# Causal attention split by blocks of 128 queries, half-width work on the last two key blocks, narrow masks

## What was changed

The two cores of a sequence now divide the queries by blocks of 128. A slot is two blocks, each with its own halo of 2 columns: 2 x 130 = 260 columns. The first block of slot s is block 4s or 4s+1, the second 4s+2 or 4s+3. For key blocks 4s+2 and 4s+3 the matmuls, exponentials and weights cover columns 130 to 259 alone (in the first attention ScalarE and VectorE do so only where both slots of the step are at such a block). Each mask matmul covers only the columns that its mask touches, and one set of masks serves all slots. Everything that works on a slot's columns has 260 instead of 258; the halo rows of the output projection are 16 instead of 8; the convolution's taps run over 258 columns instead of 256.

```diff
-CH = 258
+CH = 260
+HC = 130
...
-CHUNKS = ([0, 2, 5, 7], [1, 3, 4, 6])
+BLOCKS = ([0, 3, 4, 7, 8, 11, 12, 15], [1, 2, 5, 6, 9, 10, 13, 14])
...
-NMS = 10
-NMM = 12
+NMS = 5
+NMM = 5
+MSB_COLS = [(0, 2), (0, 130), (0, 132), (130, 260), (130, 260)]
+MML_COLS = [(0, 66), (0, 130), (130, 196), (130, 260), (0, 66)]
...
 def msb_idx(s, kb):
-    off = kb - (NKB[s] - 5)
-    return None if off < 0 else 5 * (s // 2) + off
+    off = kb - (4 * s - 1)
+    return None if off < 0 else off
 
 
 def mml_idx(s, kb):
-    off = kb - (NKB[s] - 4)
-    return None if off < 0 else 4 * (2 if s == 0 else s // 2) + off
+    off = kb - 4 * s
+    if off < 0:
+        return None
+    return 4 if s == 0 and off == 0 else off
+
+
+def c_lo(s, kb):
+    return HC if kb >= 4 * s + 2 else 0
...
@@ own columns of the normed x (CSo, the rotary table, in the same way)
             dve.wait_ge(s_nrm, 8 if n == 0 else 32)
             if n > 0:
-                dve.tensor_scalar(xO[:, n, :, 0:2], xT[:, :, 512 * n - 2:512 * n], lo, None, ALU.mult).then_inc(s_lo, 1)
+                dve.tensor_scalar(xO[:, n, :, 0:HC], xT[:, :, o - 2:o + 128], lo, None, ALU.mult).then_inc(s_lo, 1)
             else:
                 dve.memset(xO[:, n, :, 0:2], 0.0).then_inc(s_lo, 1)
-            dve.tensor_scalar(xO[:, n, :, 2:CH], xT[:, :, 512 * n:512 * n + 256], lo, None, ALU.mult).then_inc(s_lo, 1)
-            dve.wait_ge(s_lo, 2 * n + 2)
-            dve.scalar_tensor_tensor(xO[:, n, :, 0:2], xT[:, :, 512 * n + 254:512 * n + 256], u, xO[:, n, :, 0:2], ALU.mult, ALU.add)
-            dve.scalar_tensor_tensor(xO[:, n, :, 2:CH], xT[:, :, 512 * n + 256:512 * n + 512], u, xO[:, n, :, 2:CH], ALU.mult, ALU.add).then_inc(s_sel, 1)
+                dve.tensor_scalar(xO[:, n, :, 2:HC], xT[:, :, 0:128], lo, None, ALU.mult).then_inc(s_lo, 1)
+            dve.tensor_scalar(xO[:, n, :, HC:CH], xT[:, :, o + 382:o + 512], lo, None, ALU.mult).then_inc(s_lo, 1)
+            dve.wait_ge(s_lo, 2 * n + 3)
+            dve.scalar_tensor_tensor(xO[:, n, :, 0:HC], xT[:, :, o + 126:o + 256], u, xO[:, n, :, 0:HC], ALU.mult, ALU.add)
+            dve.scalar_tensor_tensor(xO[:, n, :, HC:CH], xT[:, :, o + 254:o + 384], u, xO[:, n, :, HC:CH], ALU.mult, ALU.add).then_inc(s_sel, 1)
...
@@ first attention, PE
+    def both_lo(t):
+        return min(c_lo(s, kb) for s, kb in pair_of(t))
...
-                mi = msb_idx(s, kb)
-                r = mm(PS(c, 0, CH), kT[h % 2][:, kb * 128:(kb + 1) * 128], qT[h % 2][:, s, 0:CH], start=True, stop=(mi is None))
+                mi, lo = msb_idx(s, kb), c_lo(s, kb)
+                r = mm(PS(c, lo, CH), kT[h % 2][:, kb * 128:(kb + 1) * 128], qT[h % 2][:, s, lo:CH], start=True, stop=(mi is None))
                 if mi is not None:
-                    r = mm(PS(c, 0, CH), cbf[:, IDB, :], msk[:, mi, 0:CH], start=False, stop=True)
+                    m0, m1 = MSB_COLS[mi]
+                    r = mm(PS(c, m0, m1), cbf[:, IDB, :], msk[:, mi, m0:m1], start=False, stop=True)
...
-                    r = mm(PS(2 + c, 0, CH), cbf[:, NCOM, :], SPt[t % 2][:, c, :], start=False, stop=True, skip_group_check=True)
+                    lo = c_lo(s, kb)
+                    r = mm(PS(2 + c, lo, CH), cbf[:, NCOM, :], SPt[t % 2][:, c, lo:CH], start=False, stop=True, skip_group_check=True)
...
-                r = mm(PS(2 + c, 0, CH), cbf[:, NTRI, :], SPt[t % 2][:, c, :], start=(kb == NKB[s] - 1), stop=True, skip_group_check=True)
+                lo = c_lo(s, kb)
+                r = mm(PS(2 + c, lo, CH), cbf[:, NTRI, :], SPt[t % 2][:, c, lo:CH], start=(kb == NKB[s] - 1), stop=True, skip_group_check=True)
...
-                r = mm(PS(4 + c, 0, CH), vv[h // 2 % 2][:, kb, (h % 2) * 128:(h % 2 + 1) * 128], Am[t % 2][:, c, :],
-                       start=first, stop=(kb == 0))
+                lo = c_lo(s, kb)
+                r = mm(PS(4 + c, lo, CH), vv[h // 2 % 2][:, kb, (h % 2) * 128:(h % 2 + 1) * 128], Am[t % 2][:, c, lo:CH],
+                       start=first, stop=(kb == 0), skip_group_check=True)
...
@@ first attention, ACT and DVE
-                act.activation(EZ[t % 3][:], psA[:, 0:2, 0:CH], AF.Exp).then_inc(s_ez, 1)
+                act.activation(EZ[t % 3][:, :, lo:CH], psA[:, 0:2, lo:CH], AF.Exp).then_inc(s_ez, 1)
...
-                act.activation(EC[:], psA[:, 2:4, 0:CH], AF.Exp).then_inc(s_ec, 1)
+                lo = both_lo(t - 1)
+                act.activation(EC[:, :, lo:CH], psA[:, 2:4, lo:CH], AF.Exp).then_inc(s_ec, 1)
...
-                act.activation(SPt[t % 2][:], EZ[t % 3][:], AF.Ln, bias=1.0).then_inc(s_spl, 1)
+                lo = both_lo(t)
+                act.activation(SPt[t % 2][:, :, lo:CH], EZ[t % 3][:, :, lo:CH], AF.Ln, bias=1.0).then_inc(s_spl, 1)
...
-                dve.tensor_tensor(Am[i % 2][:], EZ[i % 3][:], EC[:], ALU.mult).then_inc(s_am, 1)
+                lo = both_lo(i)
+                dve.tensor_tensor(Am[i % 2][:, :, lo:CH], EZ[i % 3][:, :, lo:CH], EC[:, :, lo:CH], ALU.mult).then_inc(s_am, 1)
...
@@ second attention, PE
-                    mi = mml_idx(s, kb)
-                    mm(PS(b, 0, CH), kn[i][:, kb * 128:(kb + 1) * 128], qn[i][:, s, 0:CH], start=True, stop=False)
-                    r = mm(PS(b, 0, CH), krT[:, kb * 128:(kb + 1) * 128], qr[i][:, s, 0:CH], start=False, stop=(mi is None))
+                    mi, lo = mml_idx(s, kb), c_lo(s, kb)
+                    mm(PS(b, lo, CH), kn[i][:, kb * 128:(kb + 1) * 128], qn[i][:, s, lo:CH], start=True, stop=False)
+                    r = mm(PS(b, lo, CH), krT[:, kb * 128:(kb + 1) * 128], qr[i][:, s, lo:CH], start=False, stop=(mi is None))
                     if mi is not None:
-                        r = mm(PS(b, 0, CH), cbf[:, IDB, :], mskm[:, mi, 0:CH], start=False, stop=True)
+                        m0, m1 = MML_COLS[mi]
+                        r = mm(PS(b, m0, m1), cbf[:, IDB, :], mskm[:, mi, m0:m1], start=False, stop=True)
                 r.then_inc(s_s, 1)
             q = t - 2
             if q >= 0:
                         pe.wait_ge(s_rl, c)
                 for e in range(2):
                     kb = 2 * j + e
-                    mm(PS(4 + c % 2, 0, CH), vm[h // 4][:, kb, (h % 4) * 128:(h % 4 + 1) * 128], Pm[q % 3][:, e, :],
+                    lo = c_lo(s, kb)
+                    mm(PS(4 + c % 2, lo, CH), vm[h // 4][:, kb, (h % 4) * 128:(h % 4 + 1) * 128], Pm[q % 3][:, e, lo:CH],
                        start=(kb == 0), stop=(kb == NKB[s] - 1))
                 for e in range(2):
                     kb = 2 * j + e
-                    r = mm(PS(6, 0, CH), cbf[:, ONES, :], Pm[q % 3][:, e, :], start=(kb == 0), stop=(kb == NKB[s] - 1))
+                    lo = c_lo(s, kb)
+                    r = mm(PS(6, lo, CH), cbf[:, ONES, :], Pm[q % 3][:, e, lo:CH], start=(kb == 0), stop=(kb == NKB[s] - 1))
...
@@ second attention, ACT
-                act.activation(Pm[t % 3][:], psA[:, b:b + 2, 0:CH], AF.Exp, scale=SC_ML).then_inc(s_p, 1)
+                h, s, j, c = mslot(t)
+                lo = c_lo(s, 2 * j)
+                act.activation(Pm[t % 3][:, :, lo:CH], psA[:, b:b + 2, lo:CH], AF.Exp, scale=SC_ML).then_inc(s_p, 1)
...
@@ halo rows of the output projection, taps of the convolution
-        return 8 if ORDER[i] == 8 else 128
+        return 16 if ORDER[i] == 8 else 128
...
-    h2T = AR.alloc("h2T", [128, 16, 4, CHP], BF16)
+    h2T = AR.alloc("h2T", [128, 16, 4, CH], BF16)
...
-                act.activation(A0[hh][:, :, 0:CH], PST(4 * hh)[:, :, 0:CH], AF.Identity, scale=gp[:, CW2 + col:CW2 + col + 1],
+                act.activation(A0[hh][:], PST(4 * hh)[:, :, 0:CH], AF.Identity, scale=gp[:, CW2 + col:CW2 + col + 1],
...
-                dve.scalar_tensor_tensor(A1[hh][:], U[:, :, 1:257], gp[:, CW1 + col:CW1 + col + 1], A0[hh][:, :, 2:CH],
+                dve.scalar_tensor_tensor(A1[hh][:], U[:, :, 1:CH - 1], gp[:, CW1 + col:CW1 + col + 1], A0[hh][:, :, 2:CH],
...
-            dve.tensor_tensor(G[:, ct, :].rearrange("p (a b) -> p a b", b=256), Gg[:], Y[1][:], ALU.mult).then_inc(s_G, 1)
+            dve.tensor_tensor(G[:, ct, :].rearrange("p (s e c) -> p s e c", e=2, c=128), halves(Gg), halves(Y[1]), ALU.mult).then_inc(s_G, 1)
...
-def _mask_pair(chunk, kb, real):
-    col = np.arange(CH)
-    qpos = np.where(col < 2, 256 * chunk - 2 + col, 256 * chunk + col - 2)
-    valid = (qpos >= 0) if real else np.ones(CH, bool)
-    kpos = 128 * kb + np.arange(128)
-    m1 = kpos[:, None] >= qpos[None, :]
-    m2 = ((kpos[:, None] // 64) > (qpos[None, :] // 64)) & valid[None, :]
-    return np.where(m1, NEG, 0.0), np.where(m2, NEG, 0.0)
+def _query_positions(r, slot):
+    first = [128 * b for b in BLOCKS[r][2 * slot:2 * slot + 2]]
+    return np.concatenate([np.arange(f - 2, f + 128) for f in first])
...
+def halves(tile):      # the two blocks of 128 in each slot, without the two columns between them
+    return bass.AP(tile, 0, [[4 * (CH - 2), 128], [CH - 2, 4], [HC, 2], [1, 128]])
```

(101 more changed lines are left out.)

## The computation

```python
def reference(x, ...):                      # x: (4, 2048, 2048) float32
    h = rmsnorm(x, g_attn_pre)
    q_sb, k_sb, v_sb, c_q, c_kv, k_rope = split(h @ w_in)
    # stick-breaking attention, 8 heads x 128, query t sees keys s < t:
    #   z = q.k / sqrt(128); a[t,s] = sigmoid(z[t,s]) * prod_{s<j<t} (1 - sigmoid(z[t,j])); o = a @ v
    o_sb = stick_breaking_attention(q_sb, k_sb, v_sb)
    # multi-head latent attention, 8 heads, low-rank q (512) and kv (256), shared rotary key of 64;
    # softmax over the keys with s // 64 <= t // 64
    q = rmsnorm(c_q) @ w_uq;  kv = rmsnorm(c_kv) @ w_ukv
    o_mla = mla_attention(q_nope, rope(q_rope), k_nope, rope(k_rope), v)
    x = x + rmsnorm(concat(rmsnorm(o_sb), rmsnorm(o_mla)) @ w_o, g_attn_post)
    h = rmsnorm(x, g_ffn_pre)
    u = causal_depthwise_conv(h @ w_up, conv_w, conv_b)     # width 3, 11264 channels
    gate, val = split(u)
    return x + rmsnorm((gelu(gate) * val) @ w_down, g_ffn_post)
```

## The kernel as it stood

| | before |
|---|---|
| median of 3 runs (lowest to highest) | 1945.46 us (1937.48 to 1945.57) |
| span of the profiled execution, slowest core | 1950.5 us (cores: 1935.5 to 1950.5) |
| TensorE matmul (PE) busy | 1840.9 us (94%), 13752 matmuls |
| TensorE weight loads (PEld) busy | 1319.9 us (68%) |
| VectorE (DVE) busy | 793.9 us (41%) |
| ScalarE (ACT) busy | 749.5 us (38%) |
| chain that ended last, by engine | PE 84%, DMA 6%, ACT 3%, DVE 3%, issue 3% |

### One profiled run, no edit

How to read it: one execution, slowest core, us unless ns; L and a number is a source line. 1 busy time by engine, 2 the same in 40 slices (tenths; PEclk the granted TensorE clock), 3 DMA queues, 4 the chain that set the end, 5 groups by cost and what they waited for, 6 DMA issues and landing times.

```text
span 1950.5 us, 36686 instructions; the slowest of 8 cores (1935.5 to 1950.5 us)
## 1 busy us (share of the span) xinstructions
PE 1840.9 (94%) x13752; PEld 1319.9 (68%) x13752; DVE 793.9 (41%) x1100; ACT 749.5 (38%) x1241; POOL 106.9 (5%) x203
## 2 busy tenths in 40 slices
PE   3899999999998999989989999999999999999995
PEld 1557777777765677754458888888888886444442
DVE  5762344444446433326554444444444442101023
ACT  2532666666686555545652222222222221101010
POOL 0000000000000000000000000000000001000000
PEclk8999999999999999999999999999999999999998
DMA  9741212111123710034455454545454466755567
GB/s 221 219 69 33 34 23 37 20 34 23 23 43 60 112 32 15 1 89 114 132 130 80 67 86 66 84 69 82 71 78 75 75 100 121 119 84 76 76 142 182
DMA packets 42122, 155.84 MB, mean 80 GB/s; under 512 B 4696, under 2 KB 6104, under 8 KB 39512
## 3 DMA queue, kind: packets, MB, share of 16 engines
q0 software_dynamic: 30128, 106.44, 35.2%
q1 hardware_dynamic: 11824, 47.05, 8.0%
HBM read 233.69 MB, written 16.78 MB: 128 GB/s over the span
## 4 chain that ended last, share of the span: by engine, by line
PE 84%; DMA 6%; ACT 3%; DVE 3%; issue 3%; SPq 0%; ACTq 0%; DVEq 0%; POOL 0%; POOLq 0%
PE psA L1391 16%; PE psB L1391 16%; PE psB L1531 6%; PE psA L1531 6%; PE psB L735 5%; PE psB L740 4%; DMA xoA<-x1s 3%; PE psB L737 2%; PE psA L1188 2%; PE psA L1190 2%; PE psA L812 2%; PE psA L793 2%; PE psA L1027 2%; PE psB L1043 2%; PE psA L1028 2%
## 5 line engine op out<-in xcount | busy, mean ns | idle before, releaser
L1391 PE MATMUL psA<-h2T,wu 128*128 128x258 bf16 x2752 | 309.7, 273 | 0.7 <-DVE Y L1426 0.7
L1391 PE MATMUL psB<-h2T,wu 128*128 128x258 bf16 x2752 | 309.7, 273 | 0.0
L1391 PEld LDWEIGHTS psA<-h2T,wu 128*128 128x128 bf16 x2752 | 269.2, 98 | 34.4 <-issue 1.0
L1391 PEld LDWEIGHTS psB<-h2T,wu 128*128 128x128 bf16 x2752 | 269.3, 98 | 33.4
L902 DVE TENSOR_TENSOR Am<-EZ,EC 128x516 bf16<-128x516 f32 x160 | 111.4, 696 | 208.1 <-ACT EC L866 207.9
L1402 ACT ACTIVATE A<-psB,gp_s 128x1032 f32<-128x1032 f32 x44 | 53.3, 1212 | 252.9 <-PE psB L1391 250.6
L1402 ACT ACTIVATE A<-psA,gp_s 128x1032 f32<-128x1032 f32 x44 | 53.4, 1213 | 211.7 <-PE psA L1391 209.5
L1418 DVE SCALAR_TENSOR_TENSOR A<-psB,gp_s,A 128x1024 f32<-128x1024 f32 x44 | 56.5, 1283 | 185.3 <-ACT A L1402 185.3
L1069 ACT ACTIVATE Pm<-psA 128x516 bf16<-128x516 f32 x160 | 95.7, 598 | 92.2 <-PE psA L1030 47.8
L866 ACT ACTIVATE EC<-psA 128x516 f32<-128x516 f32 x160 | 96.0, 600 | 88.0 <-PE psA L812 87.9
L1531 PE MATMUL psB<-wdp,G 128*128 128x512 bf16 x528 | 119.2, 379 | 0.0
(11 more groups left out here) (242 smaller groups left out, 2763.9 us busy)
## 6 DMA issues: line engine op xcount, KB each, us to landing
wu<-wup_p POOLq DMA_DIRECT2D x88, 512.0 KB, 8.7
wdp<-wdn_p POOLq DMA_DIRECT2D x44, 512.0 KB, 6.2
xa<-x_p SPq DMA_DIRECT2D x32, 512.0 KB, 12.3
wo<-w_o POOLq DMA_DIRECT2D x4, 2048.0 KB, 18.5
xr<-x_own SPq DMA_DIRECT2D x8, 1024.0 KB, 9.3
x1s<-yv SPq DMA_DIRECT2D x8, 1024.0 KB, 6.3
xoA<-x1s POOLq DMA_DIRECT2D x8, 768.0 KB, 8.6
out<-y SPq DMA_DIRECT2D x16, 384.0 KB, 4.2
```

The costliest lines, as they stand in the source:

```text
L1391: r = mm(PS(4 * hh + s, 0, CH), wu[i][hh][:, k, :], h2T[:, k, s, 0:CH], start=(k == 0), stop=(k == 15))
```

## Timing with the edit

Run time went down by 1.2%.

| | before | after |
|---|---|---|
| median | 1944.38 us (1937.48 to 1945.57, 4 runs) | 1920.7 us (1919.42 to 1923.88, 4 runs) |
| ratio | | 0.9882, 95% interval 0.9863 to 0.99 |
| span of the profiled execution | 1950.5 us | 1922.8 us |
| PE busy | 1840.9 us | 1802.1 us |

The profile after lacks the records of 84 matmuls, so its busy time is a little too low. The change makes the kernel faster by 23.7 us, 1.2%. The predicted time was 1916 us, with a range of 1905 to 1930 us.

A forecast was written before the change was run, and what follows sets the result against it. TensorE was taken to bound both attentions (except the first's last head) and the up projection. Savings of 19 and 17 us, less 6 us for added columns and halo work, made 30 us: 1916 us, range 1905 to 1930.

The forecast's parts named there:

- The cost of a column: TensorE matmuls: 0.109 us for 258 columns and 0.215 us for 512, so a column costs 0.41 ns.
- The up projection's 4.7 us: Up projection: 5632 matmuls gain 2 columns each, which costs 4.7 us.
- One small term: Mask matmuls: one of 2 columns costs 0.045 us, taking about 0.6 us off the first attention's 9.3 us mask saving.
- The first attention, 19 us forecast: First attention: 12.7 us from half width and 9.3 less 0.6 us from masks, 21.4 us, of which 19 us remain.
- a cut only for the last head: First attention's last head: keeps little of the 21.4 us, as ScalarE sets its pace and saves in 2 of 20 steps.
- The second attention, 17 us forecast: Second attention: 21.2 us of saved TensorE columns, less some 4 us going back into waits, leaves 17 us.
- the 21.2 us of the sum: Second attention: TensorE saves 12.7 us by half width and 8.5 us by masks.
- the term of the sum for what goes back into waits: Second attention, slot ends: some 4 us return to waits for ScalarE's logarithm, with less TensorE work to hide them.
- The strongest way to the other side: Attentions: exponential waits fill shortened steps; up-projection columns and a later start take back what is kept: 1947 us; slower 0.02.
- 36 us: Both attentions: the forecast saving, 19 us in the first and 17 us in the second.

## Review

### Why the prediction was right, and which of its terms was wrong

The main cause of the measured outcome is that TensorE streams fewer columns in the two attentions, where it is the engine that sets the pace for most of the time. The change took 23.7 us off (1944.38 to 1920.7 us): 17.2 us in the first attention and 9.2 us in the second, less 4.6 us in the up projection. With the last two key blocks of a slot back at full width, masks included, and everything else as changed, the kernel took 1944.4 us beside 1945.1 us for the kernel before (ratio 1.0005, interval 0.9988 to 1.0022): the half width makes the gain. With only the masks widened again the kernel took 1931.62 us (ratio 0.9932), and the two attentions 6.5 us more than with the whole change.

**The cost of a column held.** The prediction took 0.41 ns a column from the counts in two windows. The stages confirm it: the 5504 matmuls of the up projection's last 43 column tiles (the first tile's 128 lie in the stage before) took 605.4 us at 258 columns (110.0 ns each) and 610.0 us at 260 (110.8 ns), and the down projection's 512 columns take 303.7/1407 = 215.8 ns, so 0.417 ns a column and 2.5 ns for each matmul. The up projection's 4.7 us came out as 4.6. By the Trainium skill, page "TensorE: Matmul & The Clock Gate", section "Wait — 56ns, not 53.3ns?", matmuls follow each other after N/2.4 GHz plus about 2.5 ns; the trace agrees at 258, 260 and 512 columns, at a granted clock of 1.00. The half-width matmuls also cost what their columns say: in the timeline of the kernel after they start 0.05 to 0.06 us apart, each with its own weight load. One small term was too high: the prediction took 0.045 us for a matmul of 2 columns from its busy time, but eight of them in a row start 0.025 us apart.

**The first attention, 19 us forecast, 17.2 measured.** A head's removed columns are worth 2.67 us. The first head kept 2.4 us, and the next five, in which projections fill TensorE, went from 55.6 to 53.0 us and kept nearly all of it. The prediction made a cut only for the last head, whose pace ScalarE sets; that one kept some 0.6 us (48.4 to 47.8, the median of the cores). The seventh kept only 1.6 us (42.2 to 40.6): no value projections are woven into it, and TensorE's gaps there rose from 1.9 to 3.0 us. That ScalarE's work shows there is a reading and was not tested. With only the masks widened again this stage took 3.6 us more where the columns say 6.0; that is not explained.

**The second attention, 17 us forecast, 9.2 measured: this is the step that failed.** The columns were counted rightly. By the distances above TensorE's own work in this stage fell from about 200.5 to about 179.4 us, the 21.2 us of the sum. But its idle time rose from about 34 to about 46 us: the term of the sum for what goes back into waits was 4 us, and 12 us went back. The prediction saw 47.5 us busy of 50 in a window, called the stage bound by TensorE, and named only the wait for ScalarE's logarithm at the end of a slot. Gaps at that place grew by 2.8 us, about as said. What was missed is the loop over the single PSUM bank of the projections, ahead of which the gaps grew by 8.8 us (15.9 to 24.7). Usually a turn with a key projection takes 0.77 us from the first of its matmuls to VectorE's copy, 0.69 us for the copy and 0.25 us to the next matmul, 1.71 us in both kernels, more than TensorE has to do in it (1.31 us of work without masks, 1.53 with them in the kernel before). Shortening the scores in such a step only lengthens the gap.

This was shown by cutting VectorE's copies of the projections to 32 columns. The stage then took 208.4 us instead of 225.3 in the changed kernel and 221.7 instead of 234.5 in the kernel before, though neither TensorE's nor ScalarE's work changed, and the time went from the gaps ahead of the projections. The busy time had hidden the loop, because a matmul counts as busy from its start to its end, while the next could start some 0.16 us earlier: in the kernel before the list of waits shows 4.2 us of waiting for the copies and the distances between starts show 15.9 us.

With the copies cut the change is worth 13.3 us in that stage, not the full 21.2. Of the other 7.9 us, 3.2 are more waiting for ScalarE's logarithm at the ends of slots (9.8 to 13.0 us in gaps), and 3.6 lie ahead of the projections (4.0 to 7.6 us), where even with short copies a turn takes 1.21 us, and 1.40 us at the end of a slot, where VectorE multiplies by ScalarE's reciprocal before it copies; a half-width step has 1.19 us of work. This last part was read from the timeline; no run took the whole loop away. By the Trainium skill, page "TensorE: Matmul & The Clock Gate", section "Single matmul latency", a matmul of N columns takes about (398 + N)/2.4 ns to its end, by estimate 379 ns for 512 columns; the record in the trace has 379 ns. It is half of the 0.77 us that the loop spends ahead of the copy.

**The strongest way to the other side** said that waits for exponentials would fill the shortened steps, so that only a few of 36 us are kept, with 1947 us as the time. 26.4 us were kept in the two attentions. In the second, where most of the loss lies, it was not the exponentials that filled the steps: the gaps that grew most stood ahead of the projections, and they shrank when only VectorE's copies were cut.

### What to carry to other kernels

Before TensorE's saved columns are counted as time, look for a loop through a single buffer in the same stage: here matmul, VectorE's copy out of one PSUM bank, next matmul, at 1.71 us a step with a key projection, against 1.31 to 1.53 us of TensorE's work. Compare the distance between starts with the time that the columns take; the busy share (95% in the window) hides gaps of up to the matmul's own tail. Both can be read in the trace of the kernel before. After the change, a look at heads that carry more or less of the loop tells the same: of 2.65 us a head, those with 16 projections kept 0.5 us on average, those with 12 kept 1.4 us, and the one with none kept 1.9 us.

### What the runs showed of the hardware that was not expected

A matmul of 130 columns with its own load of 128 x 128 weights follows the one ahead of it after 0.05 to 0.06 us, so the weight load (a record of 96 to 98 ns, overlapping) set no floor at half width. From the last of two 512-column matmuls' modelled end (0.59 us after the first one's start) VectorE's copy began 0.18 us later, and the next matmul began 0.25 us after the copy's end: 0.43 us of a 1.71 us loop is handing over. With the copy cut to 0.19 us both distances were the same.
